# Attention of the mixer: the gatings of groups 0 and 1 in units 1 and 2, the last U pair in units 4 to 11, half of the output projection in units 18 to 31

## Chip, cores and metric

One core of one Trainium2 chip. The metric is the time of the whole program on the device, in microseconds (us), as the median of several runs; the profile is of one execution.

## The reference

The program computes one forward pass of 512 positions of width 1024: a block with a pooling mixer, one with dilated attention (each with a SwiGLU), and then two layers with modulation, in which `token_mix` stands between two SwiGLUs. The change lies in `token_mix`, which runs twice:

```python
p = h @ w_in
u = gelu(p[..., OFF_SGU_U:OFF_SGU_V])
va = gelu(p[..., OFF_SGU_V:OFF_Q])
a_out = u * (causal(w_s) @ va + b_s)        # chunked_sgu: 4 groups of 128 columns, chunks of 128
q, k, v, qi, ki, wi = ...                   # rest of p; q, k, qi, ki with a partial rotation
b_out = dsa_attention(q, k, v, qi, ki, wi)  # 8 heads of 64; keys restricted to the top 128 of an index score
return concat([a_out, b_out]) @ w_out       # 1024 x 1024
```

## The kernel before

The kernel is written by hand for each engine: one program each for SyncE (loads), GpSimd (modulation weights and a few splits), ScalarE, VectorE and TensorE, which meet in semaphores. What stands in an engine's program is done in that order, so the order of work around the change is the order in which the loops of the function `mix` issue it, in three copies: ScalarE's (L681), VectorE's (L1189) and TensorE's (L1671).

Data are float32. Each product is made of three float32r matmuls (`mm3`, whose lines are L1463, L1464 and L1465): high parts with high parts, and the two cross terms. So every operand is split into `..._hi`, rounded by ScalarE, and `..._lo`, the remainder, from VectorE. Activations lie transposed (`xT`, `h_hi`, `h_lo`: 8 chunks of 128 partitions x 512 positions).

Weights pass through a ring in slabs of 128 x 1024: SyncE loads `raw` (4 buffers), ScalarE's `split_hi` (L541) writes `w_hi`, VectorE's `split_lo` (L869) writes `w_lo` (2 buffers each). A slab can only be split when the slab two before it has been used by TensorE (`s_used`). A slab of the U columns or of the output projection feeds eight steps, each one `mm3` of 128 x 512, four to each of two output chunks; TensorE counts these steps, and `FILL` says in front of which attention unit they stand.

`mix` runs attention in 32 units: 8 heads, and in each the query blocks 0 to 3 against 1 to 4 key blocks (so a unit's width is 128, 256, 384, 512, and again). In unit u

- TensorE does the steps of `FILL[u]`, the transposes of the unit's probabilities (L1756, into bank 2 or 3), the scores of unit u+3 (into bank 0, 1 or 6), then a gating's product if one is due (`sgu`, L1706, 4 matmuls in float32), and in units 5, 9, 13, ... the values product of the head before (`values`, into bank 4);
- VectorE masks the scores of unit u+3 (L1200), takes the remainder of the unit's transposed probabilities (L1209), then does the splits, gatings and additions that are due;
- ScalarE does the Exp of unit u (L706), rounds the transposed probabilities of unit u-1 (L693), copies out a head's result in units 6, 10, ... (L699), then what is due.

The last pair of the U columns (chunks 2 and 3) is computed by `last_u` in 16 steps, in banks 5 and 7; ScalarE's Gelu for it (L718) needs two table loads, one there and one back to Exp. The gating of a group g (4 of them) is: TensorE's product in bank 5 or 7, VectorE's add of the bias (L1181) and multiply with U (L1183) into `work`, ScalarE's rounding (L722) and VectorE's remainder (L1187); the results are the operand's chunks 0 to 3 of the output projection. Groups 0 and 1 need U chunks 0 and 1, ready ahead of `mix`; groups 2 and 3 need the last U pair. `first_part` computes the half of the output projection that takes these four chunks, in 32 steps over output slabs 0 to 3, again in banks 5 and 7, and VectorE's `add_part` (L1217) adds each of its eight chunks to `xT`. The other half, from the attention's chunks 4 to 7, is `out_rest`, after `mix`. Before `out_rest` stands a short chain: the reciprocals of the Exp sums (L1246), their transposes (L1769), and their spreading over the heads (L1778).

In the kernel before the gated chunks overwrite chunks 0 to 3 of the normed input in `h_hi` and `h_lo`, so no gating's result can be written before the U pair is done: steps of the U pair in units 0 to 7, Gelu on ScalarE in unit 8, the four gatings in units 9 to 12, output steps in units 16 to 31.

## Time and profile before

| | |
|---|---|
| runs | 3: 3371.18, 3373.12, 3376.44 us; median 3373.12 |
| profiled execution | 3371.28 us; its span in the trace is 3369.6 us |
| TensorE matmuls | 3217.4 us busy, 95% |
| VectorE, ScalarE, GpSimd | 1709.1, 1255.7, 138.1 us (51%, 37%, 4%) |
| granted TensorE clock, mean | 0.968 of 2.4 GHz |
| DMA | 351.61 MB, mean 104 GB/s |

The profile of one execution gives for every instruction its engine, line, start and duration, and from the semaphores what ended an engine's wait. Busy TensorE time includes matmuls at the lower of its two clocks, 1.2 GHz, at which they take twice as long, so a stretch has to be read in its busy time and in its granted clock. The two calls of `mix` begin at 1798.76 and 2843.29 us of the span.

### The profile page before, as it was taken

How to read it: one execution, taken by the hardware profiler on the slowest of the kernel's cores; microseconds unless marked ns; L12 is line 12 of the kernel's file. 1: busy time of each engine (PE TensorE's matmuls, PEld its weight loads, DVE VectorE, ACT ScalarE, POOL GpSimd, SP SyncE). 2: the span in 40 equal slices, each digit the busy share in tenths (PEclk: the TensorE clock that was granted, in tenths of full speed). 3: DMA queues.
4: the chain of work that ended last, by engine and by line, in shares of the span. 5: the costliest groups of instructions: out<-in, count | busy, mean ns of one | idle time of the engine just before them, and what ended most of it. 6: DMA issues, size and time to landing. Idle time of an engine off the chain costs nothing.

```text
span 3369.6 us, 39406 instructions
## 1 busy us (share of the span) xinstructions
PE 3217.4 (95%) x14426; PEld 2614.2 (78%) x14426; DVE 1709.1 (51%) x2630; ACT 1255.7 (37%) x1754; POOL 138.1 (4%) x120
## 2 busy tenths in 40 slices
PE   7899999988999999999997999999999998899998
PEld 5788888856788878888775688887888776678887
DVE  6555426655655246542676565424332578453324
ACT  3344323354434224432334444323442233444422
POOL 0000000000000000000031000000000012000000
PEclk8899999989999999999998999999999999999999
DMA  3265333201455224533321245322333322123321
GB/s 111 94 195 182 103 99 100 88 13 44 131 193 168 94 81 156 193 122 94 92 74 40 69 161 192 121 96 82 98 94 100 98 69 63 32 75 95 98 94 68
DMA packets 262762, 351.61 MB, mean 104 GB/s; under 512 B 16392, under 2 KB 208136, under 8 KB 262664
## 3 DMA queue, kind: packets, MB, share of 16 engines
q1 hardware_dynamic: 240768, 270.57, 25.9%
q0 software_dynamic: 21216, 79.30, 7.2%
q8 instruction: 62, 1.02, 0.1%
q10 hardware_dynamic: 680, 0.43, 0.0%
q14 instruction: 36, 0.29, 0.0%
HBM read 349.87 MB, written 2.10 MB: 104 GB/s over the span
## 4 chain that ended last, share of the span: by engine, by line
PE 85%; DVE 10%; ACT 3%; issue 2%; DMA 0%; SPq 0%; DVEq 0%; ACTq 0%
PE bank L1463 28%; PE bank L1465 27%; PE bank L1464 27%; DVE a_score L1168 1%; DVE a_m L1162 1%; DVE sumsq L878 1%; PE bank L1531 1%; PE bank L1839 1%; DVE w_lo L869 1%; PE bank L1756 1%; ACT w_hi L541 1%; DVE rot L1079 0%; DVE turned L1078 0%; DVE xT L918 0%; PE bank L1505 0%
## 5 line engine op out<-in xcount | busy, mean ns | idle before, releaser
L869 DVE TENSOR_TENSOR w_lo<-raw,w_hi 128x1024 fp32r<-128x1024 f32 x478 | 585.1, 1224 | 1350.8 <-ACT w_hi L541 1350.8
L1463 PE MATMUL bank<-h_hi,w_hi 128*128 128x512 f32 x2928 | 1162.6, 397 | 12.6 <-DVE h_lo L913 6.3
L1464 PE MATMUL bank<-h_lo,w_hi 128*128 128x512 f32 x2928 | 1148.6, 392 | 0.0
L1465 PE MATMUL bank<-h_hi,w_lo 128*128 128x512 f32 x2928 | 1148.1, 392 | 0.0
L541 ACT ACTIVATE w_hi<-raw 128x1024 fp32r<-128x1024 f32 x508 | 538.1, 1059 | 1416.2 <-PE bank L1465 1412.0
L1463 PEld LDWEIGHTS bank<-h_hi,w_hi 128*128 128x128 f32 x2928 | 555.5, 190 | 143.2 <-issue 28.6
L1465 PEld LDWEIGHTS bank<-h_hi,w_lo 128*128 128x128 f32 x2928 | 554.8, 189 | 118.5
L1464 PEld LDWEIGHTS bank<-h_lo,w_hi 128*128 128x128 f32 x2928 | 556.2, 190 | 111.9
L1463 PE MATMUL bank<-act_hi,w_hi 128*128 (+1 forms) x1120 | 441.3, 394 | 0.0
L1465 PE MATMUL bank<-act_hi,w_lo 128*128 (+1 forms) x1120 | 439.1, 392 | 0.0
L1464 PE MATMUL bank<-act_lo,w_hi 128*128 (+1 forms) x1120 | 434.7, 388 | 0.0
L1465 PEld LDWEIGHTS bank<-act_hi,w_lo 128*128 128x128 f32 x1120 | 210.2, 188 | 49.3
L1464 PEld LDWEIGHTS bank<-act_lo,w_hi 128*128 128x128 f32 x1120 | 210.2, 188 | 47.0
L1463 PEld LDWEIGHTS bank<-act_hi,w_hi 128*128 128x128 f32 x1120 | 210.6, 188 | 41.8
L935 DVE SCALAR_TENSOR_TENSOR ada_acc<-ada_w,cact,ada_acc 128x512 f32<-128x512 f32 x252 | 189.2, 751 | 7.7
L590 ACT ACTIVATE act_hi<-work 128x512 f32 x132 | 82.0, 633 | 131.0 <-DVE work L952 131.0
L464 POOL DMA_DIRECT2D ada_w<-in_ada_w_dram x72 | 54.2, 753 | 1524.0 <-DVE ada_acc L935 1031.7
L955 DVE TENSOR_TENSOR act_lo<-work,act_hi 128x512 f32 x132 | 87.1, 692 | 21.2 <-ACT act_hi L590 21.2
L541 ACT ACT_TABLE_LOAD x67 | 86.0, 1283 | 8.3 <-issue 7.2
L585 ACT ACT_TABLE_LOAD x66 | 84.7, 1283 | 1.2
L501 POOL TENSOR_TENSOR w_lo<-raw,w_hi 128x1024 fp32r<-128x1024 f32 x30 | 75.7, 2526 | 225.3 <-ACT w_hi L541 225.3
L952 DVE TENSOR_TENSOR work<-work,bank 128x512 f32<-128x512 f32 x132 | 84.3, 679 | 0.0
(232 smaller groups left out, 2313.6 us busy)
## 6 DMA issues: line engine op xcount, KB each, us to landing
raw<-in_ffn_w_in_dram SPq DMA_DIRECT2D x176, 512.0 KB, 3.5
ada_w<-in_ada_w_dram POOLq DMA_DIRECT2D x72, 1024.0 KB, 5.5
raw<-in_ffn_w_out_dram SPq DMA_DIRECT2D x88, 512.0 KB, 3.6
raw<-in_ffn_w_gate_dram SPq DMA_DIRECT2D x44, 512.0 KB, 3.8
raw<-in_ffn_w_up_dram SPq DMA_DIRECT2D x44, 512.0 KB, 3.8
raw<-in_ffn_w_down_dram SPq DMA_DIRECT2D x44, 512.0 KB, 3.7
raw<-in_mix_w_in_dram SPq DMA_DIRECT2D x44, 512.0 KB, 3.6
raw<-in_attn_w_qkv_dram SPq DMA_DIRECT2D x24, 512.0 KB, 3.5
```

Of the source, the lines that this page charges most:

```text
L464: pool.dma_start(ada_w[:, half], w[:, 4 * half:4 * half + 4, bass.ds(i * 512 + (f % 2) * N_MOD * 512, 512)])\
L501: nc.gpsimd.tensor_tensor(w_lo[:, n % SPL, :], raw[:, n % RAW, :], w_hi[:, n % SPL, :].bitcast(F32), ALU.subtract).then_inc(s_lo, 1)
L541: nc.scalar.activation(w_hi[:, nb % SPL, :], raw[:, nb % RAW, :], ACT.Copy).then_inc(s_hi, 1)
L585: nc.scalar.activation(work[:, c, :], bank[c][:], ACT.Silu).then_inc(s_actT, 1)
L590: nc.scalar.activation(act_hi[:, bass.ds(i * 2 + c, 1), :], work[:, 2 + c:3 + c, :], ACT.Copy).then_inc(s_ahi, 1)
L869: V.tensor_tensor(w_lo[:, nb % SPL, :], raw[:, nb % RAW, :], w_hi[:, nb % SPL, :].bitcast(F32), ALU.subtract).then_inc(s_lo, 1)
L935: ins = V.scalar_tensor_tensor(out=ada_acc[:], in0=w, scalar=cact[:, k:k + 1], in1=ada_acc[:], op0=ALU.mult, op1=ALU.add)
L952: V.tensor_tensor(work[:, 2 + c, :], work[:, c, :], bank[2 + c][:], ALU.mult).then_inc(s_dveT, 1)
L955: V.tensor_tensor(act_lo[:, bass.ds(i * 2 + c, 1), :], work[:, 2 + c:3 + c, :], act_hi[:, bass.ds(i * 2 + c, 1), :].bitcast(F32), ALU.subt ...
L1463: T.matmul(dst, wh, mh, start=first, stop=False)
L1464: T.matmul(dst, wh, ml, start=False, stop=False)
L1465: return T.matmul(dst, wl, mh, start=False, stop=last)
```

## The change

The result of gatings 0 and 1 gets a place of its own (`gate_hi`, over the index keys, which are no longer needed, and `gate_lo`, over U chunks 0 and 1, which each gating reads before its remainder is written). With that, these two gatings no longer have to wait for the U pair, and three tables are set anew: `FILL`, `SGU_UNIT` and `PART_UNIT`. The splits of the output slabs on ScalarE and VectorE move with them (units 4, 8, 20, 24, 28 become 8, 12, 22, 26, 30 on ScalarE), and the waits of `last_u` and `sgu` on each other's banks 5 and 7 are set for the new order.

```diff
--- before.py
+++ after.py
@@ -232,6 +232,10 @@
         a2["vNl"] = place("a2_vNl", [P, NB, 4 * P], FR, at=reg + 20 * S * 4)
         a2["PTl1"] = place("a2_probsT_lo1", [P, PT_BLOCKS * P], FR, at=SCORE_AT)
         assert PT_BLOCKS * P * 4 <= TRI[NB] * 6
+        gate_hi = place("gate_hi", [P, 2, S], FR, at=reg + 24 * S * 4)
+        gate_lo = place("gate_lo", [P, 2, S], FR, at=reg + 26 * S * 4)
+        gated_hi = [gate_hi[:, 0, :], gate_hi[:, 1, :], h_hi[:, 2, :], h_hi[:, 3, :]]
+        gated_lo = [gate_lo[:, 0, :], gate_lo[:, 1, :], h_lo[:, 2, :], h_lo[:, 3, :]]
         yT = place("yT", [P, KC, S], at=reg)
         y_nat = place("y_nat", [P, NB, D], at=reg + KC * S * 4)
 
@@ -379,7 +383,11 @@
                 d += NF
             elif name.startswith("proj"):
                 a += sum(len(t) for _, t in (A1_GROUPS if name == "proj0" else A2_GROUPS))
-        FILL = {u: ("u", 2 * u) for u in range(8)} | {u: ("out", 2 * (u - 16)) for u in range(16, 32)}
+        FILL = {u: ("u", range(2 * (u - 4), 2 * (u - 3))) for u in range(4, 12)}
+        FILL |= {u: ("out", range(2 * (u - 18), 2 * (u - 17))) for u in range(18, 28)}
+        FILL |= {u: ("out", range(20 + 3 * (u - 28), 23 + 3 * (u - 28))) for u in range(28, 32)}
+        SGU_UNIT = (1, 2, 13, 14)
+        PART_UNIT = {20: 0, 22: 1, 24: 2, 26: 3, 28: 4, 29: 5, 30: 6}
         PO0 = [0, 24, 24 + 19]
         RO0 = [0, 16, 16 + 11]
 
@@ -709,19 +717,19 @@
                         probs_hi(u - 1)
                     if u % 4 == 2 and u >= 4:
                         o_out(u // 4 - 1)
-                    if u == 4:
+                    if u == 8:
                         split_hi(out)
-                    if u == 8:
+                    if u == 12:
                         split_hi(out + 1)
                         for idx in (2, 3):
                             act.wait_ge(s_used, nb + 2)
                             nc.scalar.activation(b_["uT"][:, idx, :], bank[3 + 2 * (idx - 1)][:], ACT.Gelu).then_inc(s_actT, 1)
-                    if 10 <= u < 14:
-                        g = u - 10
+                    if u - 1 in SGU_UNIT:
+                        g = SGU_UNIT.index(u - 1)
                         act.wait_ge(s_sgu, 4 * (m - 1) + g + 1)
-                        nc.scalar.activation(h_hi[:, g, :], work[:, 2 + g % 2, :], ACT.Copy).then_inc(s_hhi, 1)
-                    if u in (20, 24, 28):
-                        split_hi(out + (u - 20) // 4 + 2)
+                        nc.scalar.activation(gated_hi[g], work[:, 2 + g % 2, :], ACT.Copy).then_inc(s_hhi, 1)
+                    if u in (22, 26, 30):
+                        split_hi(out + (u - 22) // 4 + 2)
                 probs_hi(nu - 1)
                 o_out(nh - 1)
                 act.wait_ge(s_otr, OT0[m] + 1)
@@ -1184,7 +1192,7 @@
 
             def sgu_lo(m, g):
                 dve.wait_ge(s_hhi, H0[f"attn{m}"] + g + 1)
-                V.tensor_tensor(h_lo[:, g, :], work[:, 2 + g % 2, :], h_hi[:, g, :].bitcast(F32), ALU.subtract).then_inc(s_hlo, 1)
+                V.tensor_tensor(gated_lo[g], work[:, 2 + g % 2, :], gated_hi[g].bitcast(F32), ALU.subtract).then_inc(s_hlo, 1)
 
             def mix(m, gate):
                 t = ATT[m]
@@ -1223,19 +1231,19 @@
                     if u + 3 < nu:
                         mask_scores(u + 3)
                     probs_lo(u)
-                    if u == 5:
+                    if u == 9:
                         dve.wait_ge(s_lo, out)
                         split_lo(out)
-                    if u == 9:
+                    if u == 13:
                         split_lo(out + 1)
-                    if 11 <= u < 15:
-                        sgu_lo(m, u - 11)
-                    if 9 <= u < 13:
-                        sgu(m, bufs, u - 9)
-                    if u >= 18 and u % 2 == 0:
-                        add_part((u - 18) // 2)
-                    if u in (21, 25, 29):
-                        split_lo(out + (u - 21) // 4 + 2)
+                    if u - 2 in SGU_UNIT:
+                        sgu_lo(m, SGU_UNIT.index(u - 2))
+                    if u in SGU_UNIT:
+                        sgu(m, bufs, SGU_UNIT.index(u))
+                    if u in PART_UNIT:
+                        add_part(PART_UNIT[u])
+                    if u in (23, 27, 31):
+                        split_lo(out + (u - 23) // 4 + 2)
                     if u == nu - 8:
 
                         dve.wait_ge(s_hlo, H0[f"attn{m}"] + 4)
@@ -1699,8 +1707,10 @@
 
                 def sgu(g):
 
-                    pe.wait_ge(s_actT, AT0[f"out{m}"])
+                    if g == 0:
+                        pe.wait_ge(s_wT, m)
                     if g >= 2:
+                        pe.wait_ge(s_actT, AT0[f"out{m}"])
                         pe.wait_ge(s_sgu, 4 * (m - 1) + g - 1)
                     for b in range(NB):
                         ins = T.matmul(bank[5 + 2 * (g % 2)][:, b * P:(b + 1) * P], bufs["vaN"][:, b, g * P:(g + 1) * P],
@@ -1713,8 +1723,8 @@
                     hi, lo = slab(n, 256)
                     if step % 8 == 0:
                         pe.wait_ge(s_lo, n + 1)
-                        if step == 0:
-                            pe.wait_ge(s_wT, m)
+                    if step in (0, 4):
+                        pe.wait_ge(s_sgu, 4 * (m - 1) + step // 4 + 1)
                     k = 4 * (step // 8) + j
                     ins = mm3(bank[5 + 2 * c][:], hi[:, j, c * P:(c + 1) * P], lo[:, j, c * P:(c + 1) * P],
                               h_hi[:, k, :], h_lo[:, k, :], k == 0, k == KC - 1)
@@ -1734,7 +1744,7 @@
                     if i and j == 0:
                         pe.wait_ge(s_part, 8 * (m - 1) + 2 * i - 1 + c)
                     ins = mm3(bank[5 + 2 * c][:], hi[:, j, c * P:(c + 1) * P], lo[:, j, c * P:(c + 1) * P],
-                              h_hi[:, j, :], h_lo[:, j, :], j == 0, j == 3)
+                              gated_hi[j], gated_lo[j], j == 0, j == 3)
                     if step % 8 == 3:
                         ins.then_inc(s_even, 1)
                     if step % 8 == 7:
@@ -1746,8 +1756,8 @@
                 scores(2)
                 for u in range(nu):
                     if u in FILL:
-                        what, step = FILL[u]
-                        for s in (step, step + 1):
+                        what, steps = FILL[u]
+                        for s in steps:
                             last_u(s) if what == "u" else first_part(s)
                     pe.wait_ge(s_exp, u0 + u + 1)
                     if u >= 2:
@@ -1757,8 +1767,8 @@
                     ins.then_inc(s_tr, 1)
                     if u + 3 < nu:
                         scores(u + 3)
-                    if 9 <= u < 13:
-                        sgu(u - 9)
+                    if u in SGU_UNIT:
+                        sgu(SGU_UNIT.index(u))
                     if u % 4 == 1 and u >= 5:
                         values(u // 4 - 1)
                 values(nh - 1)
```

What TensorE issues at the start of `mix` (`a_kTh` by `a_qTh` and their kin: scores; `squares` by `probs`: transposes; `h_hi` by `w_hi` and its kin: a step of U or of the output). Before, from the scores of unit 2 on:

```order
L1463 MATMUL bank<-a_kTh,a_qTh 128x384
L1464 MATMUL bank<-a_kTl,a_qTh 128x384
L1465 MATMUL bank<-a_kTh,a_qTl 128x384
L1463 MATMUL bank<-h_hi,w_hi 128x512
L1464 MATMUL bank<-h_lo,w_hi 128x512
L1465 MATMUL bank<-h_hi,w_lo 128x512
L1463 MATMUL bank<-h_hi,w_hi 128x512
L1464 MATMUL bank<-h_lo,w_hi 128x512
L1465 MATMUL bank<-h_hi,w_lo 128x512
L1756 MATMUL bank<-squares,probs 128x128
L1463 MATMUL bank<-a_kTh,a_qTh 128x512
```

and now:

```order
L1471 MATMUL bank<-a_kTh,a_qTh 128x384
L1472 MATMUL bank<-a_kTl,a_qTh 128x384
L1473 MATMUL bank<-a_kTh,a_qTl 128x384
L1766 MATMUL bank<-squares,probs 128x128
L1471 MATMUL bank<-a_kTh,a_qTh 128x512
L1472 MATMUL bank<-a_kTl,a_qTh 128x512
L1473 MATMUL bank<-a_kTh,a_qTl 128x512
L1766 MATMUL bank<-squares,probs 128x128 x2
L1471 MATMUL bank<-a_kTh,a_qTh 128x128
L1472 MATMUL bank<-a_kTl,a_qTh 128x128
L1473 MATMUL bank<-a_kTh,a_qTl 128x128
L1716 MATMUL bank<-a_wT,a_vaN 128x128 x4
```

Where two U steps stood ahead of the first transposes there is none, and the first gating's product (L1716, the old L1706) stands behind the scores of unit 4, ahead of the transposes of unit 2.

ScalarE at the same place, before, from its table load on (`probs` from `bank`: Exp; `probsT_hi`: rounding of the transposed probabilities):

```order
L706 ACT_TABLE_LOAD
L706 ACTIVATE probs,a_den<-bank,a_nmx 128x128
L706 ACTIVATE probs,a_den<-bank,a_nmx 128x256
L693 ACTIVATE probsT_hi<-bank 128x128
L706 ACTIVATE probs,a_den<-bank,a_nmx 128x384
L693 ACTIVATE probsT_hi<-bank 128x2x128
L706 ACTIVATE probs,a_den<-bank,a_nmx 128x512
L693 ACTIVATE probsT_hi<-bank 128x3x128
L706 ACTIVATE probs,a_den<-bank,a_nmx 128x128
```

and now:

```order
L714 ACT_TABLE_LOAD
L714 ACTIVATE probs,a_den<-bank,a_nmx 128x128
L714 ACTIVATE probs,a_den<-bank,a_nmx 128x256
L701 ACTIVATE probsT_hi<-bank 128x128
L714 ACTIVATE probs,a_den<-bank,a_nmx 128x384
L701 ACTIVATE probsT_hi<-bank 128x2x128
L730 ACTIVATE gate_hi<-work 128x512
L714 ACTIVATE probs,a_den<-bank,a_nmx 128x512
L701 ACTIVATE probsT_hi<-bank 128x3x128
L730 ACTIVATE gate_hi<-work 128x512
L714 ACTIVATE probs,a_den<-bank,a_nmx 128x128
```

The rounding of a gated chunk (`gate_hi` from `work`) stands ahead of the Exp of unit 3, and the next ahead of that of unit 4.

VectorE at the end of `mix`, before, from the remainder of unit 28 on (`xT`: `add_part`; `w_lo`: `split_lo`; `a_fine`: the reciprocals):

```order
L1200 ISA a_nmx 128x1
L1209 TENSOR_TENSOR a_probsT_lo_134<-bank,probsT_hi 128x128
L1217 SCALAR_TENSOR_TENSOR xT<-bank,mod,xT 128x512
L1209 TENSOR_TENSOR a_probsT_lo_134<-bank,probsT_hi 128x2x128
L869 TENSOR_TENSOR w_lo<-raw,w_hi 128x1024
L1209 TENSOR_TENSOR a_probsT_lo_134<-bank,probsT_hi 128x3x128
L1217 SCALAR_TENSOR_TENSOR xT<-bank,mod,xT 128x512
L1209 TENSOR_TENSOR a_probsT_lo_134<-bank,probsT_hi 128x4x128
L1217 SCALAR_TENSOR_TENSOR xT<-bank,mod,xT 128x512
L1246 RECIPROCAL a_fine<-a_den 128x4x8
```

and now:

```order
L1217 TENSOR_TENSOR a_probsT_lo_134<-bank,probsT_hi 128x128
L1225 SCALAR_TENSOR_TENSOR xT<-bank,mod,xT 128x512
L1217 TENSOR_TENSOR a_probsT_lo_134<-bank,probsT_hi 128x2x128
L1225 SCALAR_TENSOR_TENSOR xT<-bank,mod,xT 128x512
L1217 TENSOR_TENSOR a_probsT_lo_134<-bank,probsT_hi 128x3x128
L1225 SCALAR_TENSOR_TENSOR xT<-bank,mod,xT 128x512
L1217 TENSOR_TENSOR a_probsT_lo_134<-bank,probsT_hi 128x4x128
L877 TENSOR_TENSOR w_lo<-raw,w_hi 128x1024
L1225 SCALAR_TENSOR_TENSOR xT<-bank,mod,xT 128x512
L1254 RECIPROCAL a_fine<-a_den 128x4x8
```

The split of the fifth output slab has moved from unit 29 to unit 31, where it stands between the last remainder and the last addition.

## Rows read from the trace of the kernel before

**Rows 1.** The page: the chain of waits that ended last, by engine

```profile
PE 85%; DVE 10%; ACT 3%; issue 2%; DMA 0%; SPq 0%; DVEq 0%; ACTq 0%
```

**Rows 2.** Stretches of `mix`: us, busy us by engine, PEclk, DMA share, GB/s

```profile
1798.70:1824.30 25.60, 25.55 (x113) 18.82 (x113) 9.46 (x31) 10.84 (x30) 0.00 (x0) 0.90 0.07 22
1824.30:1853.30 29.00, 21.69 (x101) 15.71 (x100) 16.64 (x38) 15.63 (x38) 0.00 (x0) 0.76 0.06 19
1853.30:1898.10 44.80, 44.73 (x220) 32.83 (x221) 21.59 (x55) 19.25 (x52) 0.00 (x0) 1.00 0.11 33
...
2868.80:2897.80 29.00, 21.68 (x101) 15.71 (x100) 16.64 (x38) 15.64 (x38) 0.00 (x0) 0.76 0.06 19
```

**Rows 3.** TensorE in time, `mix` start: start, us, instruction, [idle before, releaser]

```profile
1813.97 0.27 PE L1756 MATMUL bank<-squares,probs 128*128 128x128 f32 x1
```

**Rows 4.** TensorE in time, units 8 to 16

```profile
1824.32 0.33 PE L1756 MATMUL bank<-squares,probs 128*128 128x128 f32 x1
...
1829.58 0.69 PE L1756 MATMUL bank<-squares,probs 128*128 128x128 f32 x2 [4.04 <-ACT probs L706]
...
1831.02 2.07 PE L1706 MATMUL bank<-a_wT,a_vaN 128*128 128x128 f32 x8
...
1840.83 0.33 PE L1756 MATMUL bank<-squares,probs 128*128 128x128 f32 x1 [0.84 <-ACT probs L706]
...
1845.31 0.69 PE L1756 MATMUL bank<-squares,probs 128*128 128x128 f32 x2 [2.17 <-ACT probs L706]
...
1853.38 0.47 PE L1463 MATMUL bank<-h_hi,w_hi 128*128 128x512 f32 x1 [0.33 <-issue]
```

**Rows 5.** TensorE in time, units 20 to 31 and after

```profile
1865.17 0.50 PE L1463 MATMUL bank<-h_hi,w_hi 128*128 128x512 f32 x1
...
1888.85 0.50 PE L1463 MATMUL bank<-h_hi,w_hi 128*128 128x512 f32 x1
...
1891.44 0.50 PE L1463 MATMUL bank<-h_hi,w_hi 128*128 128x512 f32 x1
...
1892.24 0.40 PE L1463 MATMUL bank<-h_hi,w_hi 128*128 128x512 f32 x1
...
1898.05 0.60 PE L1756 MATMUL bank<-squares,probs 128*128 128x128 f32 x4
...
1901.86 0.60 PE L1769 MATMUL bank<-squares,a_fine 128*8 128x128 f32 x4
```

**Rows 6.** ScalarE in time: first attention's first Exp, then `mix`

```profile
685.10 0.37 ACT L763 ACTIVATE probs<-bank,a_nmx 128x128 f32<-128x128 f32 x1
...
1801.54 0.37 ACT L706 ACTIVATE probs<-bank,a_nmx 128x128 f32<-128x128 f32 x1
...
1836.18 0.63 ACT L722 ACTIVATE h_hi<-work 128x512 fp32r<-128x512 f32 x1
1836.71 0.67 ACT L706 ACTIVATE probs<-bank,a_nmx 128x512 f32<-128x512 f32 x1
```

**Rows 7.** TensorE in time, start of the first attention

```profile
685.61 0.47 PE L1839 MATMUL bank<-squares,probs 128*128 128x128 f32 x1 [0.34 <-ACT probs L763]
...
689.04 0.90 PE L1839 MATMUL bank<-squares,probs 128*128 128x128 f32 x3
```

**Rows 8.** VectorE in time, `mix`

```profile
1833.86 0.69 DVE L1183 TENSOR_TENSOR work<-work,a_uT 128x512 f32<-128x512 f32 x1
...
1892.36 0.74 DVE L1217 SCALAR_TENSOR_TENSOR xT<-bank,mod,xT 128x512 f32<-128x512 f32 x1
...
1894.11 1.21 DVE L869 TENSOR_TENSOR w_lo<-raw,w_hi 128x1024 fp32r<-128x1024 f32 x1
...
1900.58 0.34 DVE L1246 RECIPROCAL a_fine<-a_den 128x32 f32<-128x32 f32 x1
```

**Rows 9.** Stretches as in rows 2: first attention, and behind the 4.04 us gap

```profile
685.00:700.00 15.00, 14.66 (x45) 9.29 (x45) 10.25 (x28) 8.89 (x27) 0.00 (x0) 0.50 0.00 0
...
1833.00:1835.00 2.00, 2.00 (x9) 1.22 (x8) 1.38 (x2) 0.00 (x0) 0.00 (x0) 0.64 0.43 131
```

## Prediction

> **What bounds the kernel now.** I began with the chain that ended last: 85% of the span is TensorE, 10% VectorE, 3% ScalarE [rows 1]. So an edit pays only where it takes idle or half-clock time away from TensorE. The change touches the two calls of `mix` alone and leaves TensorE the same instructions, so next I cut the first call into three stretches [rows 2]. In units 0 to 7 (25.60 us) TensorE is busy 25.55 us at a mean clock of 0.90. In units 8 to 15 (29.00 us), where no projection step stands between the attention units, it is busy only 21.69 us, at 0.76. In units 16 to 31 (44.80 us) it is busy 44.73 us, at 1.00. The second call's middle stretch repeats the first to the hundredth (29.00, 21.68, 0.76), so what I find in one counts twice.
>
> Then I read TensorE in order of time. T(u) is the transposes of unit u, S(u) its scores, V(h) the value product of head h. T(4) starts at 1813.97 [rows 3]. T(8) starts at 1824.32, and the first output-projection step at 1853.38 [rows 4]. Between these two TensorE waits 4.04 us before T(9) (ScalarE is at its Gelu and two table loads), 0.84 before T(12) and 2.17 before T(13) (ScalarE stands behind the gating). From 1853.38 on, nothing holds it until T(31) at 1898.05 [rows 2, 5].
>
> **The change, part by part.** It neither adds nor removes an instruction. It leaves units 0 to 3 and 12 to 17 (ten units) without projection steps instead of 8 to 15 (eight), puts the gatings there, and packs twelve steps into units 28 to 31 instead of eight. I follow the first call by the clock of the trace, from the end of S(2), which doesn't move.
>
> *Start, to T(4).* T(0) no longer has two U steps ahead of it, but needs the Exp of unit 0, which starts at 1801.54. In the first attention an Exp of this shape starts at 685.10, and its transpose 0.51 us later [rows 6, 7]; so T(0) is at 1802.05. From T(0) to T(2) that attention takes 3.43 us at half clock (685.61 to 689.04 [rows 7]); gating 0's four products stand just before T(2) and so start at 1805.48. They end 2.07 us later [rows 4], at 1807.55. Now the chain leaves TensorE. VectorE's multiply of gating 0 ended at 1834.55 [rows 8], 1.46 us after its products (1831.02 + 2.07): here 1809.0. ScalarE's rounding of it holds that engine 0.53 us (1836.18 to 1836.71, where the next Exp starts [rows 6]). The Exp of unit 3 is queued behind it: 1809.55. It takes 0.67, with 0.14 to the transposes (0.51 less 0.37 in rows 6): T(3) is at 1810.4. Gating 1 repeats the loop. Its add is queued behind VectorE's remainder of unit 2, which needs ScalarE's copy behind the Exp of unit 3; both are 384 wide, each shorter than the 0.67 to 0.69 us of a 512-wide pass [rows 6, 8], so I take 1.0 us together, to 1811.4. With 1.42 us for add and multiply (two of 0.69 and a gap), 0.53 for the rounding and 0.51 for the Exp of unit 4, T(4) is at **1813.8**. TensorE at full clock is there some 2.7 us after T(3), at 1813.1 (a unit of this kind with a pair of steps takes 2.59, 1888.85 to 1891.44 [rows 5]), and waits. T(4) was at 1813.97: equal, but four pairs of steps fewer lie behind it.
>
> *T(4) to T(12).* Before, T(4) to T(8) is 10.35 us, with three pairs of steps and one V. Four more units, with a pair each and one V, are 11.85 us (half of 1865.17 to 1888.85, eight such units [rows 5]). T(12) is at 1813.8 + 22.2 = 1836.0.
>
> *T(12) to the first output step, now in unit 18.* Units 12 to 15 repeat the old 8 to 11 (the Gelu, then a gating in each of two units), and T(16) comes where T(12) did, since both wait for the second gating of the pair: 16.51 us (1824.32 to 1840.83 [rows 4]). The old third and fourth gatings, with the 2.17 us wait, are gone. T(16) with S(19) is 1.15 us (2.59 less a pair of steps), T(17) with S(20), the smallest scores, 0.8 by estimate, and V(3) 1.8. First output step: 20.3 us after T(12), at 1856.3. Before, the stretch took 29.06. The stall that goes here is paid back in the start's waits.
>
> *The rest, to T(31).* Units 18 and 19 have a pair each and no V, 2 x 2.59 = 5.18 us; units 20 to 27 take 23.68. Unit 28 starts at 1885.2. Unit 28 took 2.59 us and units 29 to 31 together 6.61 with two steps each [rows 5]. A third step adds 0.70 to each of four: 2.8. One wait is new. Step 24, now in unit 29, needs the part that VectorE adds in unit 28, queued there behind the masking of S(31) and the remainder of unit 28. In the old run the addition at this place starts at 1892.36 and takes 0.74 [rows 8], to 1893.10; TensorE, one step into unit 29, is there between 1892.14 (1891.44 + 0.70) and 1892.24 [rows 5]. I take 0.95 us; T(29) and V(6) are queued behind it. T(31) is at 1885.2 + 9.20 + 2.80 + 0.95 = **1898.15**, against 1898.05.
>
> *Tail.* VectorE's split of the fifth output slab (1.21 us [rows 8], about 1.13 to the next start) moves from unit 29 to behind the remainder of unit 31, ahead of the reciprocal. This then ends at 1900.58 + 1.13 + 0.34 = 1902.05 [rows 8]. TensorE asks for it at 1901.86 [rows 5]: 0.2 us lost. SyncE's and GpSimd's queues keep their order. A slab's buffer comes free up to four units later, but DMA is busy 0.06 to 0.11 of these stretches [rows 2], so nothing is late; if a load were, SyncE's next ones would only move into that room. Taken as nothing.
>
> Per call 0.1 + 0.2 = +0.3 us, together **+0.6 us** on the profiled execution's 3371.28. The median of the three runs, 3373.12, is 1.8 above that execution, so I forecast 3373.7. A measurement of this kernel can hardly tell less than 0.2% (6.7 us) from no change.
>
> **Where I chose.** The open term is TensorE's clock between 1802 and 1814, a stretch of a kind that the trace of before hasn't. One end: the first attention opens without projection steps, and from 685 to 700 it is granted 0.50, the 1.2 GHz level, though TensorE is busy 14.66 of 15.00 us [rows 9]. Other end: after the 4.04 us gap, the clock rises between 1833 and 1835 (0.64 there [rows 9]), behind one gating and inside a V. The new start has two gatings of that sort, so I take a rise at one of them; then the chain through VectorE and ScalarE sets T(4), and the result above holds. The Trainium skill bears on this ("TensorE: Matmul & The Clock Gate", Part 4: PE-mode transpose): transposes done on TensorE do not bring the full clock on. The trace agrees as far as rows 9 go. Taken alone this rule would leave the start slow until the U steps, which is rival B, at its 3379.3.
>
> **Rivals.** A, the forecast, 3373.7: chance 0.56.
> B: the clock stays at 1.2 GHz until the first U steps. After T(3) at 1810.6, S(6) and the pair of unit 4 take about 4.8 us instead of 2.7, T(4) is at 1815.4, and the next pair at half clock costs 1.2: 2.8 us a call, 5.6 on top of A's 0.6, 3379.3. For it: rows 9. Against: the gatings' products are of full width. Chance 0.22.
> C, towards a gain: the clock rises before gating 0, as early as now. (A mean of 0.90 over 25.60 us is 5.1 us at half, so it rises near 1803.8 [rows 2].) Gating 0 and all behind it come 1.8 us sooner: 3.6 us in all, 3370.1; were step 24 also in time, 1.9 more, 3368.2. Against: what is now ahead of that rise is U steps. Chance 0.14.
> D, slower: the clock stays low across units 12 to 17 too. It decides if it is not up by T(14). T(14) to V(3) is about 7.1 us of work at full clock, twice that at half, of which the 0.84 us wait and a little more hide 1.6: 5.5 us a call, 3384.7. For it: six units without steps in a row. Against: gating and V stand in the same places as in the old units 9 and 10, where it rose. Chance 0.05.
> E, faster: on top of C the Gelu's gap no longer lowers the clock, half of about 4.8 us a call: 3365.3. The gap stays 4.04 us, so 0.03.
> The order of instructions on each engine does change as said, so "nothing moves" gets no chance.
>
> **How the numbers follow.** The range goes from C with its second part, 3368.2, less 0.7 for what runs differ, to B's 3379.3 and 1.2 above: 3367.5 to 3380.5. It leaves out D, E and a little at each edge. Faster by over 0.2%: E and a little for runs beyond C: 0.06. Slower: D and B's upper edge: 0.08. Same: 0.86.
>
> **What would show it.** In the profile after: T(4) near 1813.8, with waits of up to 1 us before T(3) and 0.7 before T(4); the 4.04 us wait now before T(13); 0.84 before T(16), and no 2.17; 20.3 us from T(12) to unit 18; a wait near 0.95 us in unit 29 after one step; the last split ahead of the reciprocal. It is wrong if units 0 to 3 show 0.50 throughout (B), if T(12) to unit 18 takes over 22 us (D), or if T(31) moves by more than 3 us.

## The result, and the profile after

| | before | after |
|---|---|---|
| median of 20 runs each | 3370.22 us (3368.49 to 3379.36) | 3378.41 us (3376.32 to 3381.15) |
| after to before | | 1.0022, 95% interval 1.0016 to 1.0029 |
| profiled execution, span | 3371.28, 3369.6 us | 3378.61, 3376.9 us |
| mean granted TensorE clock | 0.968 | 0.966 |

The change makes the kernel slower by 8.2 us between the medians (0.24%), and by 0.22% as the ratio in the table has it. The interval of that ratio reaches to both sides of the 0.2% that the prediction took for the least that can be told from no change. The time, 3378.41 us, is inside the prediction's range of 3367.5 to 3380.5, in part by luck: the forecast was added to the median of three runs of the kernel before, 3373.12, and the median of 20 is 3370.22. As a difference from 3373.12 the range reaches from 5.6 us less to 7.4 more, and 8.2 lies outside it. The forecast itself, +0.6 us, was wrong by almost all of what happened.

The page's chain of waits has the same shares as [rows 1], so no other engine has become the bound:

```profile
PE 85%; DVE 10%; ACT 3%; issue 2%; DMA 0%; SPq 0%; DVEq 0%; ACTq 0%
```

I laid the prediction's stretches over both calls. T(u), S(u) and V(h) are again the transposes of unit u, the scores of unit u and the values product of head h. All figures are in us, differences of starts on TensorE; "first scores" is 1798.65 and 2848.02.

| stretch | forecast | call 1 | call 2 |
|---|---|---|---|
| first scores to T(4) | 15.04 | 17.14 | 14.94 |
| T(4) to T(12) | 22.20 | 22.78 | 22.18 |
| T(12) to the first output step | 20.30 | 22.28 | 22.66 |
| from there to T(31) | 41.85 | 42.21 | 42.63 |
| first scores to T(31) | 99.39 | 104.41 | 102.41 |
| the same before | | 99.29 | 99.30 |

Against the forecast the two calls lose 5.02 and 3.02 us by T(31), 8.04 together. Two terms carry 6.4 of it: the start of the first call (2.10), and the middle stretch of both (1.98 and 2.36).

**The start.** TensorE in time, first call, from gating 0's product (L1716) to unit 5; the second call's two gatings and its T(4) stand below it (columns: start, us, instruction, [idle before, releaser]):

```profile
1805.37 2.07 PE L1716 MATMUL bank<-a_wT,a_vaN 128*128 128x128 f32 x8
...
1808.95 2.07 PE L1716 MATMUL bank<-a_wT,a_vaN 128*128 128x128 f32 x8
1810.81 1.06 PE L1766 MATMUL bank<-squares,probs 128*128 128x128 f32 x4
...
1813.06 0.79 PE L1471 MATMUL bank<-h_hi,w_hi 128*128 128x512 f32 x1
...
1815.79 0.41 PE L1766 MATMUL bank<-squares,probs 128*128 128x128 f32 x1
...
1817.51 0.50 PE L1471 MATMUL bank<-h_hi,w_hi 128*128 128x512 f32 x1
...
2854.74 2.07 PE L1716 MATMUL bank<-a_wT,a_vaN 128*128 128x128 f32 x8
...
2858.32 1.16 PE L1716 MATMUL bank<-a_wT,a_vaN 128*128 128x128 f32 x8
...
2862.96 0.33 PE L1766 MATMUL bank<-squares,probs 128*128 128x128 f32 x1 [0.34 <-ACT probs L714]
```

The length of one fixed piece of work tells the clock. A gating's product takes 2.07 us at 1.2 GHz and 1.16 at 2.4. In the first call both take 2.07, the first U step (1813.06) takes 0.79 where at full clock it takes 0.50, and T(4) at 1815.79 takes 0.41 instead of 0.33, with no wait before it: TensorE itself is late, not the chain through the other engines. In the second call gating 1 already takes 1.16, and T(4) waits for ScalarE, as the forecast had it, though 0.34 us where that says 0.7. Stretches from the first scores on (us, busy us by engine, PEclk, DMA share, GB/s) say the same:

```profile
1798.70:1815.70 17.00, 16.32 (x53) 12.47 (x54) 9.35 (x26) 7.01 (x19) 0.00 (x0) 0.50 0.01 1
2848.00:2865.00 17.00, 15.78 (x61) 11.42 (x62) 9.62 (x27) 7.74 (x22) 0.00 (x0) 0.70 0.00 1
```

A busy TensorE (16.32 of 17.00 us) is here a TensorE at half speed.

**The middle.** TensorE from T(12) to the first output step, in the first call; the last two rows are T(16) and T(17) of the second:

```profile
1838.57 0.33 PE L1766 MATMUL bank<-squares,probs 128*128 128x128 f32 x1
...
1843.84 0.69 PE L1766 MATMUL bank<-squares,probs 128*128 128x128 f32 x2 [4.03 <-ACT probs L714]
...
1845.29 2.07 PE L1716 MATMUL bank<-a_wT,a_vaN 128*128 128x128 f32 x8
1847.01 0.77 PE L1471 MATMUL bank<-probsT_hi,a_vNh 128*64 128x512 f32 x1
...
1848.44 0.52 PE L1471 MATMUL bank<-probsT_hi,a_vNh 128*64 128x384 f32 x1
...
1851.78 1.16 PE L1716 MATMUL bank<-a_wT,a_vaN 128*128 128x128 f32 x8
...
1855.72 0.33 PE L1766 MATMUL bank<-squares,probs 128*128 128x128 f32 x1 [1.63 <-ACT probs L714]
...
1858.13 0.57 PE L1472 MATMUL bank<-a_probsT_lo,a_vNh 128*64 128x512 f32 x1
...
1858.92 0.52 PE L1471 MATMUL bank<-probsT_hi,a_vNh 128*64 128x384 f32 x1
...
1860.85 0.73 PE L1471 MATMUL bank<-gate_hi,w_hi 128*128 128x512 f32 x1
...
2901.77 0.33 PE L1766 MATMUL bank<-squares,probs 128*128 128x128 f32 x1 [1.92 <-ACT probs L714]
...
2903.09 0.69 PE L1766 MATMUL bank<-squares,probs 128*128 128x128 f32 x2
```

The instructions stand in the order that the forecast has, but the clock does not follow it. The gap before T(13) is 4.03, as before T(9) in [rows 4]. V(2) behind it then runs at 1.2 GHz to its end (its 384-wide matmul at 1848.44 takes 0.52; at full clock it takes 0.34), so the fourth gating (1851.78) and the chain behind it come later, and T(16) comes 17.15 us after T(12) instead of 16.51. Then the clock falls a second time, behind the wait before T(16), which is 1.63 and 1.92 us and not 0.84. That wait is longer because less stands in it. In the kernel before, the third of the four gatings ran in unit 11, between S(14) and the wait before T(12):

```profile
1838.83 1.16 PE L1706 MATMUL bank<-a_wT,a_vaN 128*128 128x128 f32 x8
```

No gating is left at this place in unit 15. V(3), some 1.8 us at full clock by the forecast, takes from 1857.84 to 1860.85, and in the second call the fall comes already before T(17) (0.69 for what takes 0.41 in the first). T(16) to the first output step is 5.13 and 6.03 us, where the forecast has 3.79. The old order had a second fall too: T(13) in [rows 4], behind its wait of 2.17, takes 0.69.

**The end.** TensorE in unit 29 and at T(31), and VectorE's last instructions:

```profile
1895.06 0.47 PE L1471 MATMUL bank<-gate_hi,w_hi 128*128 128x512 f32 x1 [0.85 <-DVE xT L1225]
...
1903.06 0.60 PE L1766 MATMUL bank<-squares,probs 128*128 128x128 f32 x4
...
1907.22 0.60 PE L1779 MATMUL bank<-squares,a_fine 128*8 128x128 f32 x4 [0.17 <-DVE a_fine L1254]
```

```profile
1904.93 1.22 DVE L877 TENSOR_TENSOR w_lo<-raw,w_hi 128x1024 fp32r<-128x1024 f32 x1
1906.07 0.74 DVE L1225 SCALAR_TENSOR_TENSOR xT<-bank,mod,xT 128x512 f32<-128x512 f32 x1
1906.73 0.34 DVE L1254 RECIPROCAL a_fine<-a_den 128x32 f32<-128x32 f32 x1
```

Here the forecast holds: the new wait for step 24 is 0.85 (forecast 0.95), and the last split stands ahead of the reciprocals. T(31) to the reciprocals' transposes is 4.16 us against 3.81 in [rows 5]: 0.35 lost, forecast 0.2. What follows depends on the clock again. T(31) to the first matmul of `out_rest` is 9.22 us in the first call and 9.74 in the second, against 9.31 and 9.32 before.

### The profile page after: what moved, and what is told of

The parts are those of the page before. It is cut to its first block, busy times and chain, and to the rows that moved or that the text cites. A ratio compares the mean times of both kernels' runs of the same rounds, so it can differ in the third digit from the quotient of the medians.

```text
span 3376.9 us, 39406 instructions
## 1 busy us (share of the span) xinstructions
PE 3226.2 (96%) x14426; PEld 2619.0 (78%) x14426; DVE 1710.0 (51%) x2630; ACT 1255.2 (37%) x1754; POOL 138.1 (4%) x120
## 4 chain that ended last, share of the span: by engine, by line
PE 85%; DVE 10%; ACT 3%; issue 2%; DMA 0%; SPq 0%; DVEq 0%; ACTq 0%
PE bank L1471 28%; PE bank L1473 27%; PE bank L1472 27%; DVE a_score L1176 1%; DVE a_m L1170 1%; DVE sumsq L886 1%; PE bank L1539 1%; PE bank L1849 1%; DVE w_lo L877 1%; PE bank L1766 1%; ACT w_hi L549 1%; DVE rot L1087 0%; DVE turned L1086 0%; DVE xT L926 0%; PE bank L1513 0%
## 5 line engine op out<-in xcount | busy, mean ns | idle before, releaser
L1471 PE MATMUL bank<-h_hi,w_hi 128*128 128x512 f32 x2896 | 1147.2, 396 | 12.2 <-DVE h_lo L921 6.3
L1472 PE MATMUL bank<-h_lo,w_hi 128*128 128x512 f32 x2896 | 1134.6, 392 | 0.0
L1473 PE MATMUL bank<-h_hi,w_lo 128*128 128x512 f32 x2896 | 1133.9, 392 | 0.0
L1471 PEld LDWEIGHTS bank<-h_hi,w_hi 128*128 128x128 f32 x2896 | 548.6, 189 | 140.3 <-issue 25.2
L1473 PEld LDWEIGHTS bank<-h_hi,w_lo 128*128 128x128 f32 x2896 | 548.0, 189 | 116.8
L1472 PEld LDWEIGHTS bank<-h_lo,w_hi 128*128 128x128 f32 x2896 | 548.8, 190 | 111.0
```

What stands on the lines that cost most here:

```text
L1471: T.matmul(dst, wh, mh, start=first, stop=False)
L1472: T.matmul(dst, wh, ml, start=False, stop=False)
L1473: return T.matmul(dst, wl, mh, start=False, stop=last)
```

## The experiments

Two theories. **Clock**: the loss is TensorE at 1.2 GHz, at the start of the first call and in the six units without projection steps; given a full clock, the same work loses nothing there. **Chain**: the new waits on ScalarE and VectorE set the time, and a faster TensorE would only wait longer. A third question is which of the moves is to blame. Each kernel was timed in five rounds beside the kernel before; medians of the kernel before were 3371.12 us beside experiments 1 to 4 and 3371.45 beside experiments 5 to 8. A single execution may differ from another by some 3 us outside `mix`, so times are compared by rounds and positions by the offset from the call's first scores. Distances to the changed kernel are differences of medians; taken by the ratios to the kernel before they come out up to some 2 us otherwise.

Five kernels add spare steps: `mm3` products into bank 4, which nothing reads there; they leave every result as it is. Their helper, the same in all:

```diff
+                def spare(steps, n, k, o):
+                    pe.wait_ge(s_lo, n + 1)
+                    if o:
+                        pe.wait_ge(s_o, t["h0"] + o)
+                    hi, lo = slab(n, 256)
+                    for _ in range(steps):
+                        mm3(bank[4][:], hi[:, 0, 0:P], lo[:, 0, 0:P], h_hi[:, k, :], h_lo[:, k, :], True, True)
```

**1. Spare steps at the start (e1).** The changed kernel, with work for TensorE ahead of T(0), T(1) and T(3), which needs nothing that is late:

```diff
+        WARM = {0: 2, 1: 1, 3: 1}
...
+                    if u in WARM:
+                        spare(WARM[u], nb, 0, 0)
```

> The changed kernel with four spare steps added on TensorE in the start of each call of mix (two ahead of the transposes of unit 0, one ahead of those of units 1 and 3; each is three matmuls of 128 x 512 into bank 4, whose contents nobody reads). Clock theory: the changed kernel's start is long because TensorE's clock stays low for want of dense work; with the spare steps it is at 2.4 GHz before gating 0, so T(4) comes 15.1 us after the first scores in both calls (17.1 and 14.9 in the changed kernel), and the time falls by about 2 us although 2.8 us of work per call were added. Waiting theory (the chain over VectorE and ScalarE alone sets the start, the clock does not matter): T(4) does not come sooner than 17.1 in the first call, and the time is the same or up to 5 us longer.

Measured: 3375.48 us, ratio 1.0011 (1.0002 to 1.0021), 2.9 below the changed kernel's median. T(4) comes 15.06 us after the first scores in the first call, 2.08 earlier with more work, which speaks for the clock. In the second call it comes at 15.97, 1.0 later: the clock was up in time there anyway, and the spare steps only cost. The forecast of the same offset in both calls was a miss.

**2. Spare steps in the middle (e2).** The changed kernel, with five spare steps in the 4.03 us gap and two in unit 15:

```diff
+        WARM_END, WARM_O = {12: 5, 15: 2}, {12: 2, 15: 3}
...
+                    if u in WARM_END:
+                        spare(WARM_END[u], out, 4, WARM_O[u])
```

> The changed kernel with seven spare steps in the middle of each call of mix (five behind the scores of unit 15, in the 4.03 us wait for the Gelu; two behind those of unit 18, in the wait before T(16)). Clock theory: from T(12) to the first output step it now takes about 18.1 us instead of 22.3 and 22.7, and the time falls by 8 to 9 us. Waiting theory: the stretch stays within 0.5 us of 22.3, the time within 1 us; if the spare steps are late behind their own waits, up to 3 us longer per call.

Measured: 3369.89 us, ratio 0.9994 (0.9985 to 1.0003), 8.5 below the changed kernel and level with the one before; both are what the clock theory expected. TensorE from T(12) (1839.21) to the first output step (1857.34):

```profile
1839.21 0.33 PE L1779 MATMUL bank<-squares,probs 128*128 128x128 f32 x1
...
1844.47 0.44 PE L1779 MATMUL bank<-squares,probs 128*128 128x128 f32 x2 [0.40 <-ACT probs L716]
...
1845.32 1.16 PE L1718 MATMUL bank<-a_wT,a_vaN 128*128 128x128 f32 x8
...
1853.40 0.33 PE L1779 MATMUL bank<-squares,probs 128*128 128x128 f32 x1 [0.35 <-ACT probs L716]
...
1857.34 0.45 PE L1473 MATMUL bank<-gate_hi,w_hi 128*128 128x512 f32 x1
```

T(13) comes 5.26 us after T(12), as without the spare steps (5.27): ScalarE's Gelu still sets it, and the steps only fill the wait. All that is gained lies behind: the gating takes 1.16, V(2) and V(3) run at full clock, and the first output step is at 18.13 instead of 22.28. This decides between the two theories for the middle: ScalarE's and VectorE's work is the same here, and the waits for them are shorter, because TensorE's own part of each loop (gating, V) had been the slow one.

**3. The same in the kernel before (e4).** The kernel before has the Gelu's gap too, so how much of this loss is old?

```diff
+        WARM_END, WARM_O = {8: 5, 11: 1, 12: 3}, {8: 1, 11: 2, 12: 2}
```

> The kernel before with nine spare steps in units 8 to 15 (five in the Gelu's 4.04 us wait, one in the 0.84 us wait before T(12), three in the 2.17 us wait before T(13)). Clock theory: nothing of it runs at 1.2 GHz any more, T(8) to the first output step is about 24 us instead of 29.06, and the kernel is about 10 us faster than before. Waiting theory: 29 us as before, same time within 1 us.

Measured: 3364.55 us, ratio 0.9983 (0.9973 to 0.9993), 6.6 us gained. T(8) to the first output step in the first call (columns as above):

```profile
1824.14:1849.84 25.70, 23.43 (x129) 17.01 (x128) 16.70 (x38) 15.38 (x37) 0.00 (x0) 1.00 0.07 21
```

That is 25.70 us at a granted clock of 1.00, against 29.06: 3.36 less, and 3.34 in the second call. The direction was as expected, the size was not: 24 us and a gain of 10 were too much. So much of the low clock in the middle is no product of the change; the change adds to it. With the clock up in the middle of both, the change stands 5.3 us behind by the medians (3369.89 against 3364.55), 3.7 by the ratios.

**4. Output steps into the gap (e5).** The changed kernel, but with steps 0 and 1 of the output projection in unit 16, 2 to 4 in unit 18, two in each of units 19 to 30 and 29 to 31 in the last, and splits, additions and waits to match:

```diff
-        FILL |= {u: ("out", range(2 * (u - 18), 2 * (u - 17))) for u in range(18, 28)}
-        FILL |= {u: ("out", range(20 + 3 * (u - 28), 23 + 3 * (u - 28))) for u in range(28, 32)}
+        FILL |= {16: ("out", range(0, 2)), 18: ("out", range(2, 5)), 31: ("out", range(29, 32))}
+        FILL |= {u: ("out", range(2 * u - 33, 2 * u - 31)) for u in range(19, 31)}
...
-        PART_UNIT = {20: 0, 22: 1, 24: 2, 26: 3, 28: 4, 29: 5, 30: 6}
+        PART_UNIT = {18: 0, 20: 1, 22: 2, 24: 3, 26: 4, 28: 5, 30: 6}
```

> The changed kernel with the output steps set anew and no spare work: steps 0 and 1, which need only gatings 0 and 1, ahead of the transposes of unit 16 (in the 1.6 to 1.9 us wait), and the other 30 at two a unit from unit 18 (three in 18 and 31), additions and splits one or two units earlier accordingly. This takes the wait of step 24 (0.85 us) and the late split of the fifth slab away. Clock theory and the sum of waits together: about 0.85 + 0.3 + 1.4 us of steps in a gap, and up to 1.7 us at a higher clock behind them: 5 to 8 us less than the changed kernel. If only step 24 and the split counted: 2.4 us less.

Measured: 3369.07 us, ratio 0.9996 (0.9987 to 1.0005), 9.3 below the changed kernel. That is more than the 5 to 8 us that were expected. T(31) comes at 100.40 and 97.17 us after the first scores instead of 104.41 and 102.41. The first call from the first output step on:

```profile
1854.15 0.50 PE L1471 MATMUL bank<-gate_hi,w_hi 128*128 128x512 f32 x1
...
1858.26 0.40 PE L1472 MATMUL bank<-a_probsT_lo,a_vNh 128*64 128x512 f32 x1
```

Two real steps in unit 16 do what spare ones do in experiment 2, and free of charge: they stand in the wait before T(16), which comes no later (17.16 and 16.69 us behind T(12)), and keep the clock up through V(3). T(16) to T(18) is 0.89 and 2.19 us shorter, though it holds one step more. The other 3.1 us a call come behind T(18): three steps fewer are left there (units 28 to 31 have nine instead of twelve), and step 24 no longer waits.

The early gatings and the late U pair remain in this kernel, and it is level with the kernel before. That does not make them free: T(31) is 1.11 us later than before in the first call, whose start is still 1.9 us late (17.14 against 15.21), and 2.13 us earlier in the second, so a gain and a loss cancel. What the experiment shows is that the place of the output steps carries as much as the whole loss.

**5. The late output half alone (e7).** The kernel before, with only the output half moved to units 18 to 31 as in the change:

```diff
-        FILL = {u: ("u", 2 * u) for u in range(8)} | {u: ("out", 2 * (u - 16)) for u in range(16, 32)}
+        FILL = {u: ("u", range(2 * u, 2 * u + 2)) for u in range(8)}
+        FILL |= {u: ("out", range(2 * (u - 18), 2 * (u - 17))) for u in range(18, 28)}
+        FILL |= {u: ("out", range(20 + 3 * (u - 28), 23 + 3 * (u - 28))) for u in range(28, 32)}
...
```

> The kernel before with the change's second half alone: gatings and U steps stay where they were, output steps go to units 18 to 31 (three a unit from 28), with the change's additions and splits. If this part costs only its two waits (step 24 in unit 29, 0.85 us; reciprocals behind the late split, 0.35 us): T(31) 100.2 us after the first scores instead of 99.3, 2.4 us longer in all, 0.07%. If units 16 and 17 without steps also keep the clock low: up to 3 us more per call.

Measured: 3374.70 us, ratio 1.0010 (1.0001 to 1.0019), 3.3 us lost. T(18) to T(31) takes 40.40 us in the first call against 36.58 before, 3.8 more, of which moving the steps of units 16 and 17 out of the way gives 2.98 back. That fits "four more steps and step 24's wait", 2.80 + 0.95. In the first call T(31) is 0.8 us late for it. In the second T(4) comes 0.9 later (16.09, in code that the edit doesn't touch), and TensorE runs V(2) and again V(3) at 1.2 GHz: T(31) is 4.0 us late. T(17) and the start of V(3) in that call:

```profile
2901.53 0.41 PE L1759 MATMUL bank<-squares,probs 128*128 128x128 f32 x2 [0.21 <-DVE a_probsT_lo L1212]
...
2902.35 0.64 PE L1466 MATMUL bank<-probsT_hi,a_vNh 128*64 128x512 f32 x1
```

Here the clock falls at V(3) although the trace shows no other wait than those 0.21 us since T(13). So a wait right ahead is not needed for the fall; units without projection steps can be enough, and no run here separates the two. The move alone accounts for about 40% of the loss. The rest comes with the new start and with the gatings that now stand in the same units; no run here splits it further.

**6. Steps in the gap and a full clock (e8).** Experiment 4's kernel with five spare steps in unit 12, as in experiment 2:

```diff
+        WARM_END, WARM_O = {12: 5}, {12: 2}
```

> The kernel of e5_steps_in_gap with five spare steps per call, in the Gelu's wait of unit 12 alone. Clock theory: T(12) to T(18) about 20 us, start as in e5 (17.1 and 14.9); about 6 us less than e5, 3363. Waiting theory: 3369.

Measured: 3363.74 us, ratio 0.9975 (0.9965 to 0.9985), 7.7 us below the kernel before. T(12) to T(16) in both calls, first of experiment 4's kernel, then of this one (columns as above):

```profile
1838.69:1855.85 17.16, 13.08 (x58) 9.63 (x57) 8.24 (x19) 9.45 (x20) 0.00 (x0) 0.70 0.10 32
2881.76:2898.45 16.69, 12.31 (x58) 8.98 (x57) 8.24 (x19) 9.46 (x20) 0.00 (x0) 0.80 0.11 33
```

```profile
1837.71:1851.90 14.19, 13.45 (x72) 9.90 (x71) 8.15 (x19) 9.34 (x20) 0.00 (x0) 1.00 0.13 38
2877.66:2891.86 14.20, 13.45 (x72) 9.90 (x72) 8.15 (x19) 9.35 (x20) 0.00 (x0) 1.00 0.12 38
```

Fifteen more matmuls (the records show 14), and the stretch is 2.97 and 2.49 us shorter, 5.46 for both; the medians of the kernels differ by 5.3 us (7.1 by the ratios), where 6 were expected. The busy times of VectorE and ScalarE stay the same within 0.11 us.

**7. Both places (e6).** Experiment 6's kernel and the spare steps of experiment 1:

```diff
-        WARM = {}
+        WARM = {0: 2, 1: 1, 3: 1}
```

> The kernel of e5_steps_in_gap with nine spare steps per call: four in the start, as in e1_warm_start, and five in the Gelu's wait of unit 12. Clock theory: the start is as in e1 (T(4) 15.1 and 16.0 us after the first scores), and from T(12) to T(18) it takes about 20 us instead of 23.2 and 22.8; about 7 us less than e5, 3362. Waiting theory (only queued waits count, the clock is an accident of one profile): spare steps give nothing, 3369 or up to 3 us more.

Measured: 3365.50 us, ratio 0.9983 (0.9974 to 0.9992). That is 1.8 above experiment 6 and 3.6 below experiment 4, where 7 below was expected: with a good middle no gain from the spare steps at the start shows. T(4) comes at 15.11 in the first call (17.15 in experiment 6) and at 15.71 in the second (14.95): 2.0 gained, 0.8 lost by the offsets. The stretch between the two calls, which the edit doesn't touch, was 3 us longer in this one profile, and I leave open whether the 1.8 is more than that kind of difference.

**8. A later start (e9).** Why does the same code start the first call at 17.14 and the second at 14.94? The clock's decision could hang on where in time the work happens to fall. The changed kernel, with two copies of 128 x 512 put on VectorE ahead of the last part of the projection before the first `mix`:

```diff
+                    if m == 1 and g == len(groups) - 1:
+                        for i in (2, 3):
+                            V.tensor_copy(work[:, i, :], xT[:, 0, :])
```

> The changed kernel with two VectorE copies of 128 x 512 (into work tiles that are free there) ahead of the last copies of the projection in front of the first call of mix, so that this call starts about 1.2 us later. Nothing else moves. If the 17.1 us of the first call's start against 14.9 of the second is a matter of when in the run it begins, T(4) of the first call can come at 14.9 after its first scores although the kernel does more work, and the time is 1 us shorter; if it is a property of the call (other data, other neighbours), it stays 17.1 and the time is 1.2 us longer.

Measured: 3378.65 us, ratio 1.0018 (1.0009 to 1.0027), as the changed kernel. The wait ahead of the first scores grew from 11.56 to 12.26 us, but the scores came at 1798.53, so the start was not shifted as I meant, and T(4) stayed at 17.12. The expected 1.2 us on the time did not come either. The experiment tells little.

## Why the prediction had the order of events right and the clock wrong

- **"Start, to T(4)": right in the second call, rival B in the first.** The chain that I added up (gating, VectorE, ScalarE, and once more) is there, link by link, and in the second call it gives 14.94 for a forecast of 15.04. In the first call the choice under "Where I chose", a rise at one of the gatings, failed: TensorE stayed at 1.2 GHz until S(7), the end of unit 4, and lost 2.10 us to T(4) and 0.58 behind it, 2.68 where B's price is 2.8 a call. Experiment 1 gave it back. I had made one decision for both calls; they decided differently. The Trainium skill's rule ("TensorE: Matmul & The Clock Gate", Part 4: PE-mode transpose), that transposes don't bring the full clock on, agrees with the first call and not by itself with the second, where the clock rose before any U step.
- **"T(4) to T(12)"**: 22.2 forecast, 22.78 and 22.18. Right, but for the 0.58 named above.
- **"T(12) to the first output step": the step that failed in both calls.** The sum took 16.51 us to T(16) from the old T(8) to T(12), clock included, and 3.79 at full clock behind it. It measured 17.15 and 16.63, then 5.13 and 6.03. The first part was copied with its clock: in the old order the clock rose inside V(1) (0.64 between 1833 and 1835 [rows 9]), behind the same gap and the same gating, and yet in the first call V(2) stayed slow to its end. The second part is the larger error. The wait before T(16) was put at 0.84, as before T(12), but the 1.16 us product of the third gating had stood ahead of that wait and is gone, and the wait measured 1.63 and 1.92. By itself the longer wait costs nothing, as ScalarE sets T(16) either way; it is more idle time where the clock then fell. The old second fall stood behind the wait of 2.17 us before T(13); I let that wait go with the last two gatings and the fall with it, and priced T(16) to V(3) at full clock. But the units without steps go on to 17, the longer wait stands before T(16), and the fall came behind that. This is D's mechanism, a low clock across units 12 to 17, in part: 2.0 and 2.4 us a call where D says 5.5, and I gave it 0.05. Experiments 2, 4 and 6 bear it out: with the clock up, or with steps in that wait, the stretch from T(12) to T(18) is 4.5 and 5.3 us shorter (2), 0.9 and 2.1 (4), 3.8 and 4.7 (6).
- **"The stall that goes here is paid back in the start's waits"**: in part. It was paid a second time in these same units. The Trainium skill ("TensorE: Matmul & The Clock Gate", HAM oscillation) warns that waits between bursts of matmuls bring the clock down and that each burst behind them pays. The trace agrees behind the 4.03 us wait, where T(13) runs slow (0.69); behind the much shorter wait before T(16) the clock fell too, but only amid the work that followed. Over the stretch, 1838.57 to 1860.85, 0.71 was granted. I had weighed this for the start and not for the middle.
- **"The rest, to T(31)"**: 41.85 forecast, 42.21 and 42.63. T(18) to T(31) is 40.42 and 40.41 against 36.58 before, 3.84 more for "2.80 + 0.95". Right; the 0.36 and 0.78 left over are the first output steps, still at the lower clock (0.73 in both calls, where experiment 2 has 0.45 for the same matmul).
- **"Tail"**: 0.35 for 0.2 up to the reciprocals' transposes, and by the first matmul of `out_rest` it is gone in the first call (9.22 us from T(31), against 9.31), while in the second 0.42 is lost, where the clock falls while the reciprocals are spread. **DMA "taken as nothing"**: no wait for a load shows in either call.
- **The chances.** B's price, 6.2 us over the kernel before, lay 0.5 short of the 0.2% bound, and nearly all of its 0.22 was still counted as "same". B and D each had a place in what happened, one half and some two fifths of its price: 2.7 of B's 5.6 and 4.3 of D's 11. I had treated them as separate cases, each all or nothing; a part of both is a case of its own, at 3373.7 + 2.7 + 4.3 = 3380.7, 0.2 above the end of the range; it belonged in the range and on the slower side.

In the profiled pair the two calls lose 5.03 and 3.53 us up to the first matmul of `out_rest` (at 1912.28 and 2960.17); 8.56 together. The first eight steps of `out_rest`, which run in part at 1.2 GHz in both kernels, then give back 0.70 and 0.79, because the full clock returns sooner in them (their ninth starts 7.50 and 7.38 us after the first, before 8.20 and 8.17). That leaves 7.07 us, and the profiled executions differ by 7.33; the medians differ by 8.19.

Left open: why the first call's clock rises later than the second's. In the changed kernel and in experiments 2, 4, 6 and 8, which share its start, T(4) comes at 17.12 to 17.15 and at 14.94 or 14.95, one profile each, with first scores anywhere from 1797.77 to 1799.29 and from 2840.53 to 2848.02, so chance from one execution to the next is unlikely. In the kernels with the old start the second call isn't as steady: 15.20, and 15.17 and 16.09 in experiments 3 and 5. No run here tells what ahead of the call sets it.

## What to carry to other kernels

Before work is moved out of a stretch, ask what kept TensorE's clock up there; its copy elsewhere must be costed at either clock, and a mean over both is a case too. A wait is costed with the work that stands in it: take that work out and the wait grows. Where TensorE waits on another engine inside a stretch of small matmuls, put real projection steps into that wait first (experiment 4: 9 us, a third of it between T(16) and T(18)), and if none is free, spare ones (experiment 6, 5 us more); but not where the clock rises in time without them (experiment 1, second call).
Two calls of the same function are two measurements only once both traces are read; before, one trace repeated to the hundredth, and after it did not.

## What the runs showed that I had not expected

- TensorE was busy 16.32 of 17.00 us at a granted clock of 0.50, and the identical instructions in the second call had the full clock 8.2 us sooner: the first of full-clock length starts 10.30 us after the first scores there (2858.32), and 18.50 in the first call (1817.15).
- The second fall did not show at the end of the wait before T(16), where T(16) took its full-clock 0.33 us in both calls, but behind it, amid work: 2.4 us after the 1.63 us wait had ended (within V(3)), and 0.8 us after the 1.92 us one (within S(19)).
- Adding work made the kernel faster: 15 matmuls in a wait of 4 us took 2.5 to 3 us off the stretch behind it, and the kernel before gained 0.17% from nine such steps per call alone.
